# A transformer layer in float32 on one core: second normalisation on another engine, seven convolution taps later, and the modulation product with its operands exchanged

**Profile.** The page is one execution under the profiler, slowest core; times in us unless marked ns, Lnnn a source line. Parts: engine busy times, 40 slices in busy tenths (PEclk is TensorE's granted clock), DMA queues, the critical chain, the costliest instruction groups (busy, mean ns, idle before and its releaser), DMA issues.

```text
span 1487.5 us, 22964 instructions
## 1 busy us (share of the span) xinstructions
PE 1362.6 (92%) x7717; PEld 1056.1 (71%) x7718; DVE 919.5 (62%) x1654; ACT 547.4 (37%) x1033; POOL 459.8 (31%) x587
## 2 busy tenths in 40 slices
PE   5999997999999999999999999999999999999950
PEld 1546554776777766777535789999899999999950
DVE  5379787677676775678658555444555545454436
ACT  0300235777677767522220333222332322232212
POOL 1000259233243332155500223323323323323327
PEclk9999997999999999999999999999999999999985
DMA  9844310000000010701244699767898887784553
GB/s 321 311 139 144 113 32 1 1 0 1 1 1 9 20 43 8 268 29 43 105 178 156 231 369 382 219 195 248 257 350 261 249 285 213 226 268 86 106 149 153
DMA packets 71815, 229.51 MB, mean 154 GB/s; under 512 B 6301, under 2 KB 35350, under 8 KB 59414
## 3 DMA queue, kind: packets, MB, share of 16 engines
q1 hardware_dynamic: 55862, 170.67, 30.4%
q0 software_dynamic: 15904, 58.20, 16.7%
HBM read 187.96 MB, written 42.47 MB: 155 GB/s over the span
## 4 chain that ended last, share of the span: by engine, by line
PE 72%; DVE 11%; DMA 6%; ACT 4%; POOL 3%; issue 3%; SPq 1%; POOLq 0%; ACTq 0%; DVEq 0%
PE psum L713 23%; PE psum L724 9%; DMA arena<-zn_rows,id_in 5%; PE psum L627 4%; PE psum L1271 4%; PE psum L694 3%; PE psum L1288 3%; PE psum L599 2%; PE psum L1464 2%; PE psum L1424 2%; PE psum L1448 2%; PE psum L1467 2%; PE psum L1449 2%; PE psum L1450 2%; PE psum L1465 2%
## 5 line engine op out<-in xcount | busy, mean ns | idle before, releaser
L713 PEld LDWEIGHTS psum<-arena 128*128 128x128 f32 x2688 | 305.0, 192 | 10.5 <-issue 8.1
L713 PE MATMUL psum<-arena 128*128 128x128 f32 x2688 | 307.9, 275 | 2.9 <-issue 2.3
L800 ACT ACTIVATE arena<-psum 128x128 f32<-128x128 f32 x108 | 30.0, 278 | 367.2 <-PE psum L713 367.2
L724 PE MATMUL psum<-parts 128*128 128x512 f32 x648 | 161.5, 398 | 0.0
L724 PEld LDWEIGHTS psum<-parts 128*128 128x128 f32 x648 | 117.7, 188 | 22.3
L1027 DVE SCALAR_TENSOR_TENSOR arena<-psum,w_now,gates 128x512 f32<-128x512 f32 x110 | 77.5, 746 | 82.7 <-DMA acc_rows<-arena,id_out 70.1
L1607 ACT ACTIVATE arena<-psum 128x512 f32<-128x512 f32 x160 | 95.5, 597 | 79.1 <-PE psum L1450 75.6
L1045 DVE TENSOR_TENSOR arena<-psum,arena 128x128 f32<-128x128 f32 x108 | 31.5, 291 | 142.8 <-ACT arena L800 137.3
L2049 POOL TENSOR_TENSOR prob_parts<-arena,prob_parts 128x512 fp32r<-128x512 f32 x43 | 60.7, 1412 | 157.3 <-ACT prob_parts L1609 157.3
L780 ACT ACTIVATE arena<-psum,mod 128x128 f32<-128x128 f32 x220 | 82.9, 457 | 65.3 <-PE psum L694 65.3
L1135 POOL DMA_INDIRECT acc_rows<-arena,id_out x54 | 89.7, 1661 | 27.2 <-issue 27.2
(11 more groups left out here) (288 smaller groups left out, 2508.1 us busy)
## 6 DMA issues: line engine op xcount, KB each, us to landing
arena<-in_exp_w SPq DMA_DIRECT2D x72, 1024.0 KB, 9.5
arena_b<-in_exp_w SPq DMA_DIRECT2D x24, 1024.0 KB, 9.1
arena<-in_ada_w SPq DMA_DIRECT2D x19, 1024.0 KB, 5.2
arena_b<-in_ada_w SPq DMA_DIRECT2D x5, 1024.0 KB, 12.3
arena<-in_x SPq DMA_DIRECT2D x2, 2048.0 KB, 15.2
arena_b<-in_x SPq DMA_DIRECT2D x8, 512.0 KB, 6.8
zn_rows<-arena SPq DMA_DIRECT2D x8, 512.0 KB, 2.6
acc_rows<-arena_b SPq DMA_DIRECT2D x8, 512.0 KB, 2.8
```

Source lines behind the costliest of these rows:

```text
L713: mm = nc.tensor.matmul(bank(f, P, m * P), w[:, k, f * P:(f + 1) * P], xeT[:, k, :], start=k == 0, stop=k == KD - 1)
L724: mm = nc.tensor.matmul(bank(4 + h), a[:, k, :], w[:, k, HALVES[h]], start=k == 0 and term == 0, stop=k == 1 and term == 2)
```

**Old kernel.**

- three runs: 1486.62, 1490.48, 1491.39 us (median 1490.48)
- the profiled execution: 1489.38 us, span 1487.5 us
- PE busy: 1362.6 us (92%)
- DVE busy: 919.5 us (62%)
- ACT busy: 547.4 us (37%)
- POOL busy: 459.8 us (31%)
- chain that ended last: PE 72%, DVE 11%, DMA 6%, ACT 4%, POOL 3%, issue 3%

**Computes.**

```python
mod_l = split((silu(c) @ ada_w + ada_b), 6)          # 1024 x 6144 weights, one row of c
mod_c = split(silu(c_ctx) @ ada_w + ada_b, 6)
pl = modulate(zl, mod_l[0], mod_l[1]) @ w_in          # modulate: layernorm(z) * (1 + scale) + shift
hc = modulate(zc, mod_c[0], mod_c[1])
u = a * sigmoid(g)                                    # convolution branch: 31 taps, depthwise, over tokens
y = conv(u, conv_dw) + conv_b
att_l = latent_attention(...)                         # 8 heads, 1024 queries, 1280 keys
zl = layernorm(ALPHA * zl + mod_l[2] * mix_out(...), ln1_g, ln1_b)     # "first" normalisation
h  = modulate(zl, mod_l[3], mod_l[4])                                  # "second" normalisation
zl = layernorm(ALPHA * zl + mod_l[5] * moe(h), ln2_g, ln2_b)
```

**Change tried.** Three things change.

- The second normalisation `(z - mean) * rstd` moves from DVE to ACT, as `rstd * z + shift5`. POOL computes `shift5 = -mean * rstd` behind the root, and ACT does the scaling between its copy of the mixed tile and its evacuation of a transposed one.
- Of the 11 taps between the preparations of the first head seven are left out; the loop over the attention steps, which spreads all that are left, takes them.
- The eight modulation pieces have the weights as the stationary block (128x128) and the two vectors as the moving one, so that the result stands in columns; the copy by ACT and the transpositions fall away. The host lays `ada_w` out so that a piece is 8 KB in a row for each partition, where it was 8 runs of 1 KB.

```diff
@@ POOL
                 pool.wait_ge(var3, norm_no(kind, i))
                 inv_root1(i).then_inc(rstd3, 1)
+                if kind == "second":
+                    pool.wait_ge(rstd3, norm_no(kind, i))
+                    nc.gpsimd.tensor_scalar(shift5[:, i:i + 1], mv[:, i, 0:1], -1.0, rstd[:, i:i + 1],
+                                            ALU.mult, ALU.mult).then_inc(shift3, 1)
@@ ACT
+            def second_scale(i):
+                act.wait_ge(shift3, i + 1)
+                if i >= 2:
+                    act.wait_ge(zn_out[i % 2], 16 * (i // 2))
+                    act.wait_ge(zT_done, i - 1)
+                nc.scalar.activation(zst[:, i % 2, :], z1[:, i, :], ACT.Identity, bias=shift5[:, i:i + 1],
+                                     scale=rstd[:, i:i + 1]).then_inc(zst_ready, 1)
             mix_round(act, 2)
             for i in range(LT - 1):
                 if i + 3 < LT:
                     mix_round(act, i + 3)
+                second_scale(i)
                 if i == LT - 2:
                     gate_half(0, 0)
                 keep_turn(i)
+            second_scale(LT - 1)
             gate_half(0, 1)
@@ DVE, second_norm
                 dve.wait_ge(gain3, i + 1)
                 variance(i)
-                dve.wait_ge(rstd3, norm_no("second", i))
-                if i >= 2:
-                    dve.wait_ge(zn_out[i % 2], 16 * (i // 2))
-                    dve.wait_ge(zT_done, i - 1)
-                nc.vector.tensor_scalar(zst[:, i % 2, :], z1[:, i, :], mv[:, i, 0:1], rstd[:, i:i + 1],
-                                        ALU.subtract, ALU.mult).then_inc(zst_ready, 1)
@@ DVE, preparations of the first head
             for before in range(NT + 1):
                 first(before)
-                tap()
+                if before < 4:
+                    tap()
@@ PE, modulation
             for q in range(8):
-                r = q // 2
                 pe.wait_ge(ada_in[q], 16)
-                if q == 6:
-                    pe.wait_ge(mod_rows, 1)
-                for k in range(KD):
-                    mm = nc.tensor.matmul(bank(5 + r % 3, 256, 256 * (q % 2))[0:2, :], sc[:, k:16:8], ada[q][:, k, :],
-                                          start=k == 0, stop=k == KD - 1)
+                for s in range(2):
+                    for k in range(KD):
+                        mm = nc.tensor.matmul(bank(4, 2, 2 * (2 * q + s)), ada[q][:, k, P * s:P * (s + 1)], sc[:, k:16:8],
+                                              start=k == 0, stop=k == KD - 1)
                 mm.then_inc(ada_used, 1)
-                if q in (3, 5):
-                    mod_cols(r - 1)
-            mod_cols(2)
-            mod_cols(3).then_inc(mod_sum, 1)
@@ ACT, modulation
-            for r in range(4):
-                act.wait_ge(ada_used, 2 * r + 2)
-                nc.scalar.copy(mrow[0:2, 512 * r:512 * (r + 1)], bank(5 + r % 3)[0:2, :]).then_inc(mod_rows, 1)
@@ DVE, modulation
-            dve.wait_ge(mod_sum, 1)
+            dve.wait_ge(ada_used, 8)
@@ SP, a piece
-                sp.dma_start(ada[at], ada_w[:, a:a + 256].rearrange("(k p) f -> p k f", p=P))\
-                    .then_inc(ada_in[at], 16)
+                sp.dma_start(cut(ada_at[at], KD * 256), ada_w[a // 256]).then_inc(ada_in[at], 16)
@@ host
+    arrays["ada_w"] = np.ascontiguousarray(
+        arrays["ada_w"].reshape(KD, P, 24, 256).transpose(2, 1, 0, 3).reshape(24, P, KD * 256))
```

More of the change, by code:

```diff
@@ L286, in build @@
                    for n in range(count)]
-        mrow = cut(OE, 2 * D)
         ada_ones = cut(OE + NT * QKV + 3 * 256, P)
@@ L406, in build @@
         ada_summed = sem("ada_summed")
-        mod_sum = sem("mod_sum")
-        mod_rows = sem("mod_rows")
         mod_ready = sem("mod_ready")
@@ L493, in build @@
         wout_high, wout_low, mix_high, mix_low = (sem(n) for n in ("wout_high", "wout_low", "mix_high", "mix_low"))
-        var3, rstd3, norm3, gain3, zst_ready = (sem(n) for n in ("var3", "rstd3", "norm3", "gain3", "zst_ready"))
+        var3, rstd3, shift3, norm3, gain3, zst_ready = (sem(n) for n in ("var3", "rstd3", "shift3", "norm3", "gain3", "zst_ready"))
         zn_out = [sem("zn_out0"), sem("zn_out1")]
```

**Effect.** Run time went up by 0.54%.

| | before | after |
|---|---|---|
| median of the runs | 1490.48 us | 1499.41 us |
| lowest to highest | 1486.62 to 1491.43 us (5 runs) | 1496.3 to 1501.34 us (5 runs) |
| ratio to before | | 1.0054, 95% interval 1.0034 to 1.0074 |
| profiled execution | 1489.38 us, span 1487.5 us | 1496.3 us, span 1494.2 us |
| PE busy | 1362.6 us | 1379.1 us |

What follows compares the result with a forecast made beforehand. PE was taken to bound most of the program. Gains of 5 (projection loop) + 2.5 (first head) - 1 (taps) + 1.5 (modulation) = 8 us off 1490.5 gave 1482 us, between 1475 and 1489.

Steps and rivals of the forecast that it cites:

- A piece of the modulation costs 3.8 us after the change: Modulation: a piece goes from 3.5 to 3.6 us to 3.8 us, with 32 two-column instructions at 0.12 us each.
- The modulation wins 1.5 us: Modulation: six pieces lose 1.5 us, dropped copy and transpositions save 2.5, an earlier transfer perhaps 1; 1.5 us gained.
- The strongest way to a slower end: Modulation: PE's clock falls to 1.2 GHz, pieces take 7.7 us, 23 us more, about 1507 us; any slower end 0.08.
- A slower end of any kind: Whole kernel: slower 0.08, against 0.77 for faster by over 0.3% and 0.15 for within 0.3%.
- The projection loop wins 5 us: Projection loop: DVE falls from 13.28 to about 9.5 us a turn, PE at some 12.0 becomes the limit; 5 us gained.
- The first head starts 2.5 us sooner without the last taps before it: Start of the attention: without the last taps before the first row maximum, the first head starts some 2.5 us sooner.
- The seven taps cost 1 us in the attention: Attention: seven taps add 8.5 us of DVE work, mostly in DVE's idle time; charged at 1 us.
- The sum without the modulation: Whole kernel: projection loop 5 us plus first head 2.5 less taps 1, leaving out the modulation's 1.5.

**Why the prediction was wrong.**

The prediction was 1482 us, faster by 8; it came out at 1499.4, slower by 9. **The cause is TensorE's clock.** With the modulation weights as stationary blocks and only two moving columns behind each load, TensorE runs at 1.2 GHz through all eight pieces, and an instruction takes 0.214 us and not 0.11 to 0.12. With the old product alone put back the kernel took 1482.9 us, so the exchange costs 16.5 us. With the new product kept and its two columns read 64 times over, 128 columns in place of 2, it took 1480.5 us, and the granted clock was 1.00 from 3.5 us into the third piece on. With PE warmed up ahead by products of 512 columns the two-column instructions started at 0.09 us each at a granted clock of 1.00, which then fell to 0.50 and stayed there to the end of the stream. What in the stream keeps the clock low was not looked into further.

Point by point:

- *A piece of the modulation costs 3.8 us after the change, 32 instructions at the 0.12 us that the same form takes later in the kernel before.* This is the step that failed. A piece measured 7.0 us, 32 instructions at 0.214. The row was of the right form (128x128 weights, two columns), but its instructions stand in bursts of eight between products of 512 columns, at the high clock; they still take 0.12 us each in the kernel after. A price was taken from a row without asking at which clock that row had run.
- *The modulation wins 1.5 us.* It lost 16.7 us at the sum that makes the modulation, and 18.3 us at the first product behind it, since the transpositions that follow began slowly too. Two parts of the step were right: the transfer with runs of 8 KB brought the third piece 1.6 us sooner, and without the copy and the transpositions the 128-column variant had the result at 50.7 us, 1.3 us ahead of the kernel before. So with the high clock, and 128 columns, the gain came near to the forecast one.
- *The strongest way to a slower end is that the clock falls to 1.2 GHz: 7.7 us a piece, about 1507 us.* This is near to what happened, at 7.0 us a piece and with 1499.4 us. In the kernel after the clock did not fall, it was low from the start: the first piece, at 12.32 us, already took 6.96. The 1507 does not follow from the rival's own terms; 1490.5 - 8 + 23 is 1505.5. A slower end of any kind was given a chance of 0.08. The rows spoke for more: the only two-column rows of before stood between products of 512 columns, and in the kernel before the first two modulation pieces took 5.82 and 5.22 us against 3.62 for later ones, with a granted clock of 0.60 from 20 to 24 us.
- *The projection loop wins 5 us: DVE had been the limit, and PE, with 12.0 us a turn of its own, becomes it.* The total was right, 4.8 us, but not its make-up. Two turns took 24.7 us, 12.4 each after 13.28, so a turn wins 0.9 and not 1.3; the terms as given, four to five turns at 1.3 and 1 us more, would make 6.2 to 7.5 and not 5. PE had not waited in each turn. It waited 6.3 us in four waits for DVE, and now waits 3.3 us in three for ACT, whose scaling takes 1.24 us where DVE took 2.82 to 5.00. That is 3.0 us. Some 1.6 us more is an estimate from the clock: before, a wait of 2.66 us was followed by a stretch at the low clock, and the turn from there took 662.01 - 648.56 = 13.45 us, where the same turn now takes 674.58 - 662.75 = 11.83. The stretches of PE, of the kernel before and then of the kernel after (us, PE busy (instructions), granted clock, DMA share, GB/s):

```profile
646.00:648.50 2.50, 0.00 (x0) 1.00 0.00 0
650.00:652.00 2.00, 2.00 (x7) 0.50 0.27 111
654.00:662.00 8.00, 8.00 (x37) 1.00 0.00 0
```

```profile
664.00:666.00 2.00, 2.00 (x11) 1.00 0.37 150
```

- *The first head starts 2.5 us sooner without the last taps before it.* Right: with the old product put back, DVE's first row maximum came at 229.16 us, where it stood at 231.64 before. The first scores start 3.6 us sooner.
- *The seven taps cost 1 us in the attention.* The attention grew by 0.7 us in the kernel after, by 0.8 in the 128-column variant and by 2.3 with the old product put back. Why the cost differs was not found.
- *The sum without the modulation*, 5 + 2.5 - 1 = 6.5 us, was 7.6 us (1490.5 to 1482.9). How it divides between taps and scaling was read from the traces alone; neither was run alone.

How far to trust the granted clock in the profile mattered as well. For the kernel after, the stretch of 40 to 68 us, all of it the modulation's two-column products, says 1.00 while 135 instructions take 28 us; the run with PE warmed up says 0.50 at the same pace. These are the stretches of PE of the kernel after:

```profile
40.00:60.00 20.00, 20.00 (x95) 1.00 1.05 405
60.00:68.00 8.00, 8.00 (x40) 1.00 0.29 121
```

The pace decides. In the run with 128 columns 0.22 us an instruction went with 0.50 and 0.11 with 1.00, so 28.00 / 135 = 0.21 us is the pace of the low clock whatever the column says. The second line also clears the transfers: they were ending (DMA share 0.29 after 1.05), and the pace did not change. The Trainium skill, "TensorE: Matmul & The Clock Gate", section "Seeing it yourself", warns that the clock events in a profile have been seen to be unreliable; the two lines agree with that. The same page, section "What's actually happening", has the low clock as the default from which activity lifts the engine. The traces agree for wide products: in the 128-column variant the granted clock was 0.50 at first in the third piece and 1.00 from 31 us on. For the two-column stream, in which PE was busy without a gap, the pace shows the low clock all the same.

**What to carry to other kernels.**

A stream of 128x128 weight loads with a few columns behind each is no cheap way to get a product in columns on TensorE: here it ran at half the clock, and the same product with 128 columns made the kernel 18.9 us faster than with 2. Take the price of an instruction from a row that runs at the clock which the new place will have, and ask what stands around that row. Where such a product is wanted, the moving operand can be widened by reading the same columns again. At the high clock that took 0.108 us an instruction against 0.09 with two columns, far less than the clock brought, and the extra columns of PSUM are simply left unread. Against the old product put back (1482.9 us) the 2.4 us that the widened one is ahead are not clear of the spread of the runs. A shorter wait can also be worth more than its own length: in the projection loop a wait of 2.66 us was followed by a stretch at the low clock, and the wait of 1.44 us in its place was not.

**What the runs showed of the hardware that was not expected.**

- PE and PEld were both busy without a gap for 40 us at the pace of the low clock: 0.214 us an instruction with 2 moving columns, 0.215 with 32. With 128 it was 0.11.
- The two-column stream lost a clock that was already up: in the run with PE warmed up, eleven instructions in a microsecond at 20.75 us, six by 24 us, granted clock 1.00 and then 0.50.
- The granted clock in the profile said 1.00 for 28 us in which the pace was that of 1.2 GHz. In the warmed-up run it said 1.00 up to 13 us too, while the added products took 0.86 us each and then 0.43.
- The transpositions after the stream started slow too: six or seven in a microsecond up to 73 us and twelve from 74 us on. Of the 18.3 us that the first product behind the modulation lagged, 1.6 were lost in them. In the warmed-up run the same six or seven went with a granted clock of 0.50, and twelve with 1.00.
